# A sixth slot for the ring of gathered expert rows, and half the scratch for GpSimd's transfer descriptors

## The chip, the cores and the metric

The kernel runs on all 8 cores of one Trainium2 chip, the same program on each, with different tokens. The metric is the device time of the slowest core in microseconds (us). All arithmetic is in 32-bit floating point.

## The reference

A decoder trunk of two layers over 512 tokens of width 1024. Layer 0 mixes tokens by differential attention, layer 1 by grouped-query attention in a window of 128 tokens with learned sinks. Each is followed by a PEER channel mixer, which is what this change touches:

```python
q = (xb @ w_query).reshape(Tb, PK_HEADS, 2, PK_KEY_DIM // 2)
sc = jnp.einsum('thcd,hcnd->thcn', q, sub_keys)
s1, i1 = lax.top_k(sc[:, :, 0], K)          # K = 16 of 128 keys, two halves
s2, i2 = lax.top_k(sc[:, :, 1], K)
cand = (s1[..., :, None] + s2[..., None, :]).reshape(Tb, PK_HEADS, K * K)
cidx = (i1[..., :, None] * PK_N_KEYS + i2[..., None, :]).reshape(Tb, PK_HEADS, K * K)
top_s, pos = lax.top_k(cand, K)
eidx = jnp.take_along_axis(cidx, pos, axis=-1)
g = jax.nn.softmax(top_s, axis=-1)
u = u_emb[eidx]
hval = jax.nn.gelu(jnp.einsum('thkd,td->thk', u, xb), approximate=False)
w = (g * hval).astype(xb.dtype)
return jnp.einsum('thk,thkd->td', w, v_emb[eidx])
```

Every token so picks 8 heads x 16 experts out of 16384, and for each needs a row u and a row v of 1024 numbers. Around every mixer stands x <- LayerNorm(alpha*x + f(x)).

## The kernel before

Each core owns 64 tokens and computes for itself what they need: keys and values of layer 0 for all 512 tokens, and the first layer's output for its 64 tokens and the 128 in front of them (192 tokens, 6 blocks of 32), then the second layer for its own 64 (2 blocks of 32). So the PEER mixer runs over 8 blocks (`BLOCKS`), m = 0 to 5 with the first layer's tables and 6 and 7 with the second's.

A block takes 32 steps (`STEPS`). The 128 partitions hold 32 tokens x 4 groups of heads, and a step k treats one expert per partition. The tables u and v are laid side by side in memory, so one indirect DMA fetches for each of the 128 partitions one row of 2048 numbers, 8192 bytes: u in the first half, v in the second. The steps of all blocks, s = 32 m + k, run through one ring of `RING` slots of [128, 2048] in SBUF. One step is a chain across the engines:

- POOL (GpSimd, L517 to L536) waits, at k = 0 and 16, for the indices of the next 16 steps, and from s = `RING` on for the sum of step s - `RING` (`pv_done`, L532), and issues the gather into `ring[s % RING]`; the landing raises `got[s % RING]`.
- VectorE (`dot`, L1322 to L1332) waits for that landing and multiplies u with the token, in place, with the sum over the row as result.
- ScalarE (`weigh`, L1060 to L1072) makes GELU of it on the diagonal of a [128, 32] matrix and multiplies with the gate.
- PE (`sum_experts`, L729 to L739) multiplies this diagonal matrix with v and adds to `accA` over the 32 steps, one product for each quarter of the columns. Each of these 4 products raises `pv_done`, and the fourth frees the slot.

Between the steps every engine does other work in a fixed order that is written out by step numbers (`plan`, L485 and the functions before it): the attention of the later blocks of layer 0, the norms, the queries and scores of the next block (`route`), whose indices VectorE finds by two rounds of maxima, and, during blocks 5 and 6, the whole second layer's attention for the next block. All engines run their instructions in program order, so a stage that waits holds up the steps behind it. `route` writes the indices into one of two buffers (`eidx`); before it overwrites one, from block 2 on, it waits for all slots' `got` up to the block before last (L1267 to L1271).

SP issues the plain loads. The large ones while the gathers run are the weights of the second layer: `sw_w` 5120 KB, `wo1` 4096 KB and `wq` 4096 KB.

Where memory is shared in time, `overlay` (L114) lays groups of tensors over each other. `ring_region` (L146) holds first `da_xh`, `da_xl` and `da_w` (16 + 16 + 8 KB of a partition) and later the ring (5 x 8 KB). [...]

Of the kernel before, what the change touches and what calls it, by code (L numbers as in the profile page):

```python
# [39 lines left out]
BLOCKS0 = Q // TB  # L40
BLOCKS = BLOCKS0 + OWN // TB
A_BLOCKS = WINDOW // TB
RING = 5

NT = T // P
HEADS = 8
# [81 lines left out]
def trunk(nc, a, out):  # L128
# [3 lines left out]
    with ExitStack() as ctx:  # L132
# [5 lines left out]
        def sem(name):  # L138
            return ctx.enter_context(nc.semaphore("ew_" + name))
# [7 lines left out]
                         [("da_xh", [P, C, T], F32R), ("da_xl", [P, C, T], F32R), ("da_w", [P, W_RING, D], F32)],  # L147
                         [("ring", [P, RING, 2 * D], F32)])
        xh, xl, w = region["da_xh"], region["da_xl"], region["da_w"]
        ring = [region["ring"][:, n] for n in range(RING)]  # L150

# [81 lines left out]

        got = [sem(f"got{n}") for n in range(RING)]
        xrep_ready = sem("xrep_ready")
# [73 lines left out]
        def sums_done(steps):  # L309

            return QUARTERS * steps
# [206 lines left out]
        def _(pool):  # L518
            for m in range(BLOCKS):
                for k in range(STEPS):  # L520
# [7 lines left out]
                    if s == 0:  # L528

                        pool.wait_ge(v_done, 2 * NT)  # L530
                    if s >= RING:
                        pool.wait_ge(pv_done, sums_done(s - RING + 1))  # L532
                    pool.indirect_dma_start(  # L533
                        out=ring[s % RING], out_offset=None, in_=a[f"pk_uv{int(m >= BLOCKS0)}"],
                        in_offset=bass.IndirectOffsetOnAxis(ap=eidx[:, m % 2, k:k + 1], axis=0)
# [1109 lines left out]
```

## Time and profile before

| | |
|---|---|
| median of 3 runs | 1090.31 us (1084.37 to 1094.38) |
| the profiled execution | 1083.24 us |
| its span on the slowest core (core 1) | 1081.4 us |
| spans of the 8 cores | 1068.6 to 1081.4 us |
| busy, share of that span | PE 51%, VectorE 61%, ScalarE 40%, GpSimd 28% |
| gathers | 256, first issued at 175.1 us, last at 1057.1 us |
| mean DMA rate over the span | 289 GB/s |

The profile is one execution, seen on its slowest core. Its parts are: busy time of the engines; the span in 40 slices of 27 us, each digit a busy share in tenths; the DMA queues (q0 is GpSimd's, q1 that of the plain loads); the chain of waits that ended last; and groups of instructions by line, with the mean duration of one and the idle time of the engine just ahead of it, put down to what ended it. DVE is VectorE, ACT ScalarE, POOL GpSimd, SP SyncE. "DMA share" in a stretch is the mean busy share of the 16 DMA engines there. The first 175 us, before the first gather, are layer 0's projections and the first block's attention and routing.

### The profile page before, as it was taken

To read this page: it belongs to the slowest core of one execution; us is meant where nothing else is said; L and a number is where in the kernel's file an instruction comes from. 1 tells how busy PE (TensorE), PEld (TensorE's weight loads), DVE (VectorE), ACT (ScalarE), POOL (GpSimd) and SP (SyncE) were. 2 spreads that over 40 slices of the span, in tenths; PEclk is the share of its full clock that TensorE was granted. 3 is DMA by queue.
4 is the path that set the end of the run, shared out by engine and by line. 5 is a ranking of instruction groups with operands and counts; after the bars stand their busy time and mean duration, and the time that the engine had idled before them with its cause. 6 is when DMAs were issued, how large, how long until landed. Compare 5 with 4: busy or idle time off the path is not lost.

```text
span 1081.4 us, 13675 instructions; the slowest of 8 cores (1068.6 to 1081.4 us)
## 1 busy us (share of the span) xinstructions
PE 548.1 (51%) x4994; PEld 264.6 (24%) x4994; DVE 660.3 (61%) x1597; ACT 432.9 (40%) x1019; POOL 306.3 (28%) x263
## 2 busy tenths in 40 slices
PE   4998962465246345446245023383566355633332
PEld 4886731122012112112111000030232122210000
DVE  3666137674686796885386035865556886587434
ACT  3764343355345536365324022252343434433222
POOL 0000002333223333433233024344333432234441
PEclk9999985567566666667566555565566567755555
DMA  6459604999698999999998999999998999999994
GB/s 208 132 183 268 194 1 137 338 315 314 218 312 275 320 327 318 325 339 292 332 340 280 342 329 343 346 312 344 342 339 283 321 335 339 301 330 335 334 338 172
DMA packets 45475, 312.34 MB, mean 289 GB/s; under 512 B 5464, under 2 KB 6360, under 8 KB 11488
## 3 DMA queue, kind: packets, MB, share of 16 engines
q0 software_dynamic: 36864, 268.45, 74.3%
q1 hardware_dynamic: 8544, 43.02, 12.6%
q8 instruction: 39, 0.64, 0.2%
q14 instruction: 28, 0.23, 0.1%
HBM read 311.19 MB, written 0.26 MB: 288 GB/s over the span
## 4 chain that ended last, share of the span: by engine, by line
DMA 34%; DVE 27%; PE 24%; ACT 10%; issue 4%; POOL 0%; SPq 0%; DVEq 0%; POOLq 0%; ACTq 0%
DMA ring<-in_pk_uv,ew_eidx 32%; DVE ring L1331 9%; PE accA L737 6%; PE cb L651 2%; ACT ew_gelu L1067 2%; DMA da_w<-in_da_w 2%; ACT ew_by_token L1099 1%; ACT ew_diag L1071 1%; PE accB L691 1%; DVE ew_stats L1411 1%; PE cb L858 1%; PE cb L611 1%; DVE da_nmax L1366 1%; DVE cb L1361 1%; DVE ew_scratch L1218 1%
## 5 line engine op out<-in xcount | busy, mean ns | idle before, releaser
L533 POOL DMA_INDIRECT ring<-in_pk_uv,ew_eidx x256 | 305.4, 1193 | 751.8 <-PE accA L737 560.1
L737 PE MATMUL accA<-ring,ew_diag 128*32 128x256 f32 x2048 | 246.9, 573 | 473.5 <-ACT ew_diag L1071 473.2
L1331 DVE SCALAR_TENSOR_TENSOR ring<-ring,ew_xrep 128x1024 f32<-128x1024 f32 x256 | 311.1, 1224 | 251.8 <-DMA ring<-in_pk_uv,ew_eidx 249.5
L1067 ACT ACTIVATE ew_gelu<-sel,ew_h 128x32 f32<-128x32 f32 x256 | 82.2, 321 | 444.5 <-DVE ring L1331 443.0
L737 PEld LDWEIGHTS accA<-ring,ew_diag 128*32 128x32 f32 x2048 | 53.6, 134 | 637.9 <-ACT ew_diag L1071 593.2
L1071 ACT ACTIVATE ew_diag<-ew_gelu,ew_gates 128x32 f32<-128x32 f32 x256 | 82.7, 323 | 9.3
L1339 DVE TENSOR_TENSOR da_whl<-da_w,da_whl 128x1024 fp32r<-128x1024 f32 x24 | 29.3, 1221 | 18.9 <-ACT da_whl L937 18.8
L1067 ACT ACT_TABLE_LOAD x27 | 34.6, 1283 | 0.5
L1099 ACT ACTIVATE ew_by_token<-cb 32x256 f32<-32x256 f32 x48 | 18.0, 376 | 40.4 <-PE cb L651 17.5
L937 ACT ACTIVATE da_whl<-da_w 128x1024 fp32r<-128x1024 f32 x24 | 25.4, 1061 | 21.2 <-DMA da_w<-in_da_w 20.9
L570 PE MATMUL accA<-da_xh,da_whl 128*128 128x512 f32 (+1 forms) x64 | 23.7, 371 | 15.5 <-DVE da_xl L1522 13.5
L691 PE MATMUL accB<-ew_wq,ew_xTb 128*32 128x256 f32 x384 | 30.1, 470 | 0.5 <-ACT ew_xTb L1021 0.5
L651 PE MATMUL cb<-da_wo,da_oT 128*32 128x256 f32 x384 | 29.9, 476 | 0.4 <-ACT da_oT L1003 0.4
L571 PE MATMUL accA<-da_xl,da_whl 128*128 128x512 f32 (+1 forms) x64 | 23.6, 368 | 0.0
L572 PE MATMUL accA<-da_xh,da_whl 128*128 128x512 f32 (+1 forms) x64 | 23.3, 365 | 0.0
L1405 DVE SCALAR_TENSOR_TENSOR ew_xB<-ew_xB,ew_by_token 32x1024 f32<-32x1024 f32 x8 | 9.7, 1213 | 21.4 <-ACT ew_by_token L1099 21.3
L572 PE MATMUL accB<-da_xh,da_whl 128*128 128x512 f32 (+1 forms) x64 | 21.2, 332 | 0.0
L571 PE MATMUL accB<-da_xl,da_whl 128*128 128x512 f32 (+1 forms) x64 | 21.2, 332 | 0.0
L570 PE MATMUL accB<-da_xh,da_whl 128*128 128x512 f32 (+1 forms) x64 | 21.2, 332 | 0.0
L963 ACT ACTIVATE da_E<-cb,da_nmax 128x512 f32<-128x512 f32 (+1 forms) x24 | 15.5, 649 | 14.2 <-DVE da_nmax L1367 14.1
L1331 DVE DVE_READ_ACCUMULATOR ring<-ring,ew_xrep 128x1 f32 x256 | 20.9, 82 | 0.0
L1361 DVE TENSOR_TENSOR cb<-cb,da_pad 128x1024 f32<-128x1024 f32 (+1 forms) x12 | 13.7, 1140 | 10.6 <-PE cb L611 10.6
(232 smaller groups left out, 985.8 us busy)
## 6 DMA issues: line engine op xcount, KB each, us to landing
da_w<-in_da_w SPq DMA_DIRECT2D x24, 512.0 KB, 4.5
ew_sw_w<-in_sw_w SPq DMA_DIRECT2D x1, 5120.0 KB, 24.0
da_wo<-in_da_w_o SPq DMA_DIRECT2D x4, 1024.0 KB, 8.2
ring<-in_pk_uv,ew_eidx POOLq DMA_INDIRECT x256, 11.3
ew_wo<-in_sw_w_o SPq DMA_DIRECT2D x1, 4096.0 KB, 41.1
ew_wq<-in_pk_wq SPq DMA_DIRECT2D x1, 4096.0 KB, 46.5
ew_wq<-in_pk_wq SPq DMA_DIRECT2D x1, 3072.0 KB, 12.3
da_x_stage<-in_x_t SPq DMA_DIRECT2D x4, 512.0 KB, 8.2
```

What stands on the lines that cost most here:

```text
L533: pool.indirect_dma_start(out=ring[s % RING], out_offset=None, in_=a[f"pk_uv{int(m >= BLOCKS0)}"], in_offset=bass.IndirectOffsetOnAxis(ap= ...
L570: pe.matmul(part, whl[:, slot, 0, cols], xh[:, c, toks], start=(c == 0), stop=False)
L571: pe.matmul(part, whl[:, slot, 0, cols], xl[:, c, toks], start=False, stop=False)
L572: last = pe.matmul(part, whl[:, slot, 1, cols], xh[:, c, toks], start=False, stop=(c == C - 1))
L651: last = pe.matmul(bank[quad], oT0[:, c], wo[:, c, cols], start=(c == 0), stop=(c == HEADS - 1))
L691: last = pe.matmul(accB[quad, 1, 0:D // QUARTERS], xTb[:, c], wq[:, c, cols], start=(c == 0), stop=(c == C - 1))
L737: pe.matmul(accA[quad, m % 2, 0:D // QUARTERS], diag[:, s % 4], ring[s % RING][:, D:][:, cols], start=(k == 0), stop=(k == STEPS - 1)).the ...
L1067: act.activation(spread[:, s % 4], sel[:], ACT.Gelu, scale=h[:, m % 2, at]).then_inc(gelu_done, 1)
L1071: act.activation(diag[:, s % 4], spread[:, s % 4], ACT.Copy, scale=gates[:, m % 2].rearrange("p a b -> p (a b)")[:, at]).then_inc(diag_rea ...
L1099: last = act.activation(by_token[part, cols], bank[quad, 0:D // QUARTERS], ACT.Copy)
L1331: dve.scalar_tensor_tensor(out=u, in0=u, scalar=1.0, in1=xrep[:, b], op0=ALU.mult, op1=ALU.mult, accum_out=h[:, b, k:k + 1]).then_inc(dot_ ...
L1339: dve.tensor_tensor(whl[:, g % SLOTS, 1], w[:, g % W_RING], whl[:, g % SLOTS, 0].bitcast(F32), ALU.subtract).then_inc(wl_ready, 1)
```

## The change

The ring gets six slots. `RING` stands in every wait that has to do with the ring: POOL's for a free slot, VectorE's for a landing, and the loop ahead of the overwriting of the indices; so all of them follow. `ring_region` grows from 40 to 48 KB of a partition. [...]

```diff
@@ -40,7 +40,7 @@
 BLOCKS0 = Q // TB
 BLOCKS = BLOCKS0 + OWN // TB
 A_BLOCKS = WINDOW // TB
-RING = 5
+RING = 6
 
 NT = T // P
 HEADS = 8
@@ -1631,7 +1631,7 @@
     import numpy as np
     from concourse.bass_utils import run_bass_kernel_spmd
 
-    nc = bacc.Bacc("TRN2", target_bir_lowering=False)
+    nc = bacc.Bacc("TRN2", target_bir_lowering=False, dynamic_dma_scratch_size=8192)
     shared, own = lay_out(np, **{k: np.asarray(v) for k, v in inputs.items()})
     shared = {k: np.ascontiguousarray(v) for k, v in shared.items()}
     own = [{k: np.ascontiguousarray(v) for k, v in mine.items()} for mine in own]
```

## Rows read from the trace of the kernel before

**Rows 1.** The page: span, 40 slices, queues, chain.

```profile
span 1081.4 us, 13675 instructions; the slowest of 8 cores (1068.6 to 1081.4 us)
...
DMA  6459604999698999999998999999998999999994
...
q0 software_dynamic: 36864, 268.45, 74.3%
...
DMA ring<-in_pk_uv,ew_eidx 32%; DVE ring L1331 9%; PE accA L737 6%; PE cb L651 2%; ACT ew_gelu L1067 2%; DMA da_w<-in_da_w 2%; ACT ew_by_token L1099 1%; ACT ew_diag L1071 1%; PE accB L691 1%; DVE ew_stats L1411 1%; PE cb L858 1%; PE cb L611 1%; DVE da_nmax L1366 1%; DVE cb L1361 1%; DVE ew_scratch L1218 1%
```

**Rows 2.** The page, groups: busy, mean ns of one, idle before it and its releaser.

```profile
L533 POOL DMA_INDIRECT ring<-in_pk_uv,ew_eidx x256 | 305.4, 1193 | 751.8 <-PE accA L737 560.1
...
L1331 DVE SCALAR_TENSOR_TENSOR ring<-ring,ew_xrep 128x1024 f32<-128x1024 f32 x256 | 311.1, 1224 | 251.8 <-DMA ring<-in_pk_uv,ew_eidx 249.5
```

**Rows 3.** The gather's line L533 over the whole span: issues, waits, landing.

```profile
L533 POOL DMA_INDIRECT ring<-in_pk_uv,ew_eidx x256: 932/938/2017, 175.1 to 1057.1; - x128
...
  PE accA L737: 560.1, 225
  DVE ew_eidx L1318: 173.5, 1
...
DMA to landing us min/median/max: 5.8/11.3/43.0
```

**Rows 4.** Stretches: length, busy us of each engine, clock, DMA share, GB/s.

```profile
183.00:1068.00 885.00, 407.34 (x4083) 155.57 (x4087) 564.84 (x1407) 343.90 (x856) 300.41 (x251) 0.60 0.96 320
1012.00:1066.00 54.00, 19.45 (x144) 3.63 (x144) 21.19 (x35) 11.30 (x35) 22.00 (x16) 0.50 1.00 342
276.00:300.00 24.00, 7.68 (x60) 2.35 (x64) 16.74 (x59) 6.04 (x15) 6.34 (x6) 0.50 0.65 200
516.00:528.00 12.00, 3.71 (x68) 1.27 (x60) 3.77 (x6) 6.87 (x15) 4.11 (x4) 0.64 1.08 378
```

**Rows 5.** Stretches as in rows 4, the seven dips.

```profile
324.00:336.00 12.00, 8.69 (x68) 3.26 (x72) 9.23 (x15) 6.09 (x17) 4.60 (x5) 0.50 0.67 204
348.00:360.00 12.00, 8.36 (x120) 4.15 (x116) 8.14 (x32) 4.54 (x14) 5.78 (x6) 0.76 0.92 309
480.00:492.00 12.00, 5.57 (x44) 1.69 (x44) 9.58 (x18) 9.59 (x20) 3.57 (x4) 0.50 0.86 290
564.00:588.00 24.00, 10.06 (x88) 3.77 (x92) 20.36 (x50) 8.45 (x21) 10.02 (x8) 0.53 0.86 292
708.00:720.00 12.00, 10.55 (x55) 4.05 (x54) 8.82 (x20) 6.83 (x14) 5.34 (x6) 0.50 0.93 302
804.00:840.00 36.00, 26.17 (x252) 12.65 (x250) 17.37 (x29) 14.26 (x38) 11.95 (x10) 0.66 0.86 302
912.00:936.00 24.00, 16.21 (x154) 7.70 (x154) 12.82 (x20) 9.37 (x22) 7.22 (x7) 0.71 0.91 321
```

**Rows 6.** L533 landings from 1012 to 1068 us, then 804 to 840 us.

```profile
DMA to landing us min/median/max: 11.2/11.9/12.3
...
DMA to landing us min/median/max: 5.8/7.7/8.5
```

**Rows 7.** Timeline of POOL and VectorE: start, duration, instruction, idle before it.

```profile
180.27 0.93 POOL L533 DMA_INDIRECT ring<-in_pk_uv,ew_eidx  x1 [0.27 <-issue]
187.16 1.89 POOL L533 DMA_INDIRECT ring<-in_pk_uv,ew_eidx  x1 [5.96 <-PE accA L737]
...
286.68 0.17 DVE L1272 CAST ew_eidx<-ew_eidf 128x16 uint32<-128x16 f32 x1
...
287.12 1.67 POOL L533 DMA_INDIRECT ring<-in_pk_uv,ew_eidx  x1 [13.87 <-PE accA L737]
...
828.92 1.92 POOL L533 DMA_INDIRECT ring<-in_pk_uv,ew_eidx  x1 [4.12 <-PE accA L737]
...
825.11 1.20 DVE L1331 SCALAR_TENSOR_TENSOR ring<-ring,ew_xrep 128x1024 f32<-128x1024 f32 x1
...
837.49 1.23 DVE L1331 SCALAR_TENSOR_TENSOR ring<-ring,ew_xrep 128x1024 f32<-128x1024 f32 x1 [4.02 <-DMA ring<-in_pk_uv,ew_eidx]
```

## The prediction

> **What bounds the kernel now.** I began with the page. The digits of the DMA row are almost all 9 behind the first quarter [rows 1]: the core's 16 DMA engines, not a compute engine, are what is full. What fills them is queue q0, the gathers: 268.45 MB and 74.3% of their time over the whole span. And the chain that ended last gives 32% of the span to their landing, more than to any other line [rows 1]. The groups by line then show who waits for whom around the ring of expert rows: POOL, which issues the gathers, sits idle 560.1 us for PE's sum (L737), that is for a slot to come free, and VectorE's dot (L1331) sits idle 249.5 us for a landing [rows 2]. A full ring and late landings together mean that the transfers are the limit most of the time. What the view of the gather's line adds: 173.5 us were spent on the first indices, before any gather, and the median landing comes 11.3 us after the issue [rows 3].
>
> The question is how much of the time the transfers are not the limit. The stretches say it [rows 4]. From 183 to 1068 us, where the gathers run, the DMA engines are 0.96 busy and move 320 GB/s. From 1012 to 1066 us, where nothing but gathers, dots and sums is left, they are 1.00 busy at 342 GB/s: one gather, 268.45/256 = 1.049 MB, every 3.07 us. There landings take 11.2 to 12.3 us [rows 6], so about 11.9/3.07 = 3.9 gathers are in flight; the fifth slot is the one that is being read. That is a queue that never runs dry, and another slot there only lengthens the landing.
>
> Idle DMA time in the long stretch is 885 x 0.04 = 35.4 us. Of it 24 x 0.35 = 8.4 us lie at 276 to 300 us, at the start of block 1 [rows 4]. The idle time there is put down to PE, but PE's sum had freed the slot earlier: POOL starts at 287.12, just behind the copy of the indices at 286.68 [rows 7]; it is the indices that are late. Seven dips are different [rows 5]: there VectorE and PE are held up by attention or routing work, slots are freed late, POOL waits for PE, and the queue is short. In the longest, 804 to 840 us, a gather lands 7.7 us after its issue, not 11.9 [rows 6]. What this costs is seen one by one in the timelines [rows 7]: VectorE finds its data there at 825.11 (no wait), but the gather issued only at 828.92, 4.12 us after POOL could have gone on, keeps the dot at 837.49 waiting 4.02 us.
>
> **The change, part by part.** It removes no instruction of any engine's work.
>
> First, the sixth slot. Each gather's wait moves from the sum five steps back to the sum six steps back. In a steady stretch this buys nothing: 342 GB/s stay 342 GB/s, and the landing becomes 11.9 + 3.07 = about 15 us. In a dip the queue enters with one more gather in it, so the engines run dry up to 3.07 us later, or less where the dip is shorter. From rows 5, idle share by length, capped at 3.07: 324 us, 0.33 x 12 = 4.0, counts 3.07; 348 us, 0.08 x 12 = 0.96; 480 us, 0.14 x 12 = 1.68; 564 us, 0.14 x 24 = 3.4, counts 3.07; 708 us, 0.07 x 12 = 0.84; 804 us, 0.14 x 36 = 5.0, counts 3.07; 912 us, 0.09 x 24 = 2.16. The sum is 14.9 us. A transfer that comes earlier helps only if VectorE would have waited for it at the end of the dip; the 4.02 us in [rows 7] say that it does, at 804. The gap at 276 us is the indices' and stays whole.
>
> Against this stands that dips are partly made good today: at 516 to 528 us the core moved 378 GB/s, above its steady 342 [rows 4]. [...] I take a tenth of the 14.9 off: 13.4 us.
>
> [...]
>
> Bounds of this term. Below: 0, if the end of each dip is set by VectorE's own work and not by landings. Above: all idle time but that of the indices, 35.4 - 8.4 = 27 us; and farther, if the low rate itself comes from short queues, (1 - 320/342) x 885 = 57 us less (1 - 200/342) x 24 = 10 us, so 47 us. I take 13: the dips' own rows are nearest. It will more likely be more than less, since the 9 us of idle time outside these windows may also yield something.
>
> Second, GpSimd's descriptor scratch is halved to 8192 bytes of a partition. No row shows how much of it is used. What the rows show: a gather is 36864/256 = 144 packets, 9 for each of 16 DMA engines [rows 1], and five gathers have been in flight together, since five are issued back to back at 175 to 181 us and the sixth waits for PE, not for room [rows 7]. So the full scratch holds at least 5 gathers, and half of it surely 2.5; above that it is open. The duration of one issue instruction, mean 1193 ns, median 938, maximum 2017 [rows 2, 3], shows no wait of the kind that a full scratch would give. The cost taken is 0; if it is not, see the third rival.
>
> [...]
>
> Third, small things. Before the first index of blocks 2 to 7 VectorE waits for each slot's semaphore; there will be six waits for five, 6 more in all, satisfied long before; between 0 and the 0.27 us that POOL's sequencer takes between two issues without a wait [rows 7], so 1.6 us at most, behind which only the copy of indices stands. I take 0. Nothing is put in front of SP's queue, and POOL's keeps its order; the first sixth gather can go at 181.5 instead of 187.16 [rows 7], into a stretch in which the queue is full anyway. ScalarE and PE wait for the same events as before. [...]
>
> **Sum.** The profiled execution took 1083.24 us (span 1081.4) and would take 1083.2 - 13 = 1070. The median of the runs shown, 1090.31, lies 7 us above it; on that scale the forecast is 1090.3 - 13 = 1077 us, -1.2%.
>
> **Rivals.**
>
> A: *the transfers are hidden anyway.* VectorE is 17.37 of 36 us busy in the longest dip and waits for PE and ScalarE in most of the rest; data that come 3 us earlier then only wait. [...] For: 0.96 busy leaves little, and the steady stretches gain nothing. Against: the 249.5 us wait for landings and the 4.02 us one after the dip. Time: 0 to 8 us less, about 1086.
>
> B: *more than the cap.* With few gathers in flight a landing costs 7.7 us [rows 6], so two in flight give only one per 3.85 us; the lost rate, not only the idle share, comes back. Half of the 47 us is 24: 1066.
>
> C, slower: *the halved scratch holds back POOL.* Its place is L533, which would wait for old descriptors instead of for PE. It decides from the point where fewer than three gathers fit: three in flight at 7.7 us still give one per 2.6 us, two give one per 3.85 us against (1057.1 - 175.1)/255 = 3.46 now [rows 3], so +0.39 x 255 = +100 us, 1190 us. For: nothing in the trace. Against: five fit now, so two and a half would have to be all that is left.
>
> D: *the sixth slot is never filled*, because indices come at the last moment: at each block start the gather could go one step earlier than the indices allow. This is so at 287 [rows 7]. Against it as a rule: 225 of POOL's waits, 560.1 us, ended with PE's sum [rows 3], and there are only 15 such block halves. Time 1090.
>
> **How the numbers follow.** Forecast (gain of 8 to 20 us) 0.50, B 0.13, A 0.25, D 0.04, C 0.04, and 0.04 for other losses of a few us, as small loads of SP that land later behind a longer gather queue. About 1% (10.9 us) is what a measurement of this kernel can tell from no change. Of the forecast case most lies beyond it (0.43), and all of B: faster 0.56; A, D and the rest of the forecast case are within it: 0.36; C and the other losses are slower: 0.08. The forecast case alone would be 1070 to 1083. The range takes in B's middle and beyond at one end, and at the other no change with the 4 us by which the runs shown exceed their median: 1058 to 1094.
>
> **What would show it.** In the profile after: the landing median near 14 us and 15 in the last stretch, at the same 342 GB/s; the DMA share of the long stretch at 0.97 to 0.98, its rate near 325; POOL's wait for PE still the largest; VectorE's wait for landings smaller by about the gain; the dip at 804 with fewer idle microseconds, that of the indices at 276 unchanged. A is shown by dips that are shallower while VectorE's dots after them come no earlier; C by L533 instructions much longer than 2 us or waits of POOL that PE does not end. The prediction is wrong if the landings lengthen and the end does not move, or if the steady rate falls under 342.

## The result: 0.9% faster, and the profile after

| | before | after |
|---|---|---|
| median, 20 runs each | 1093.74 us (1084.37 to 1112.54) | 1083.37 us (1078.80 to 1088.32) |
| ratio | | 0.9909, 95% interval 0.9891 to 0.9927 |
| the profiled execution's span | 1081.4 us | 1077.0 us |

The kernel gains 1093.74 x (1 - 0.9909) = 10.0 us. The ratio compares only runs in which no half of the chip ran at a lower granted clock. The two profiled executions lie closer together, 4.4 us on their slowest cores: the one before was faster than each of the 20 timed runs, the one after is their fastest. The page of the kernel after, in the parts that answer to [rows 1] and [rows 2] (span, 40 slices, q0, chain, groups of instructions):

```profile
span 1077.0 us, 13675 instructions; the slowest of 8 cores (1061.7 to 1077.0 us)
...
DMA  6449602999699999999999999999999899889994
...
q0 software_dynamic: 36864, 268.45, 74.3%
...
DMA ring<-in_pk_uv,ew_eidx 32%; DVE ring L1331 8%; PE accA L737 6%; DMA da_w<-in_da_w 3%; ACT ew_by_token L1099 2%; ACT ew_gelu L1067 2%; ACT ew_diag L1071 1%; PE accB L691 1%; PE cb L651 1%; PE cb L858 1%; DVE ew_stats L1411 1%; PE cb L869 1%; ACT L1067 1%; POOL ring L533 1%; ACT L963 1%
...
L533 POOL DMA_INDIRECT ring<-in_pk_uv,ew_eidx x256 | 294.3, 1149 | 757.9 <-PE accA L737 562.0
...
L1331 DVE SCALAR_TENSOR_TENSOR ring<-ring,ew_xrep 128x1024 f32<-128x1024 f32 x256 | 310.0, 1223 | 212.8 <-DMA ring<-in_pk_uv,ew_eidx 211.0
```

VectorE's idle time for landings (L1331) falls from 249.5 to 211.0 us, and POOL's longest wait is still the one for PE, 562.0 us after 560.1. The stretches, in the columns of [rows 4]:

```profile
183.00:1063.00 880.00, 409.75 (x4079) 157.99 (x4079) 566.88 (x1412) 342.81 (x857) 290.53 (x253) 0.60 0.97 324
1008.00:1062.00 54.00, 19.44 (x148) 3.61 (x144) 22.72 (x37) 11.57 (x36) 21.71 (x15) 0.50 0.99 357
276.00:300.00 24.00, 6.79 (x50) 1.57 (x50) 17.18 (x69) 8.87 (x20) 6.35 (x6) 0.50 0.62 215
852.00:864.00 12.00, 3.64 (x32) 0.60 (x24) 11.00 (x42) 2.31 (x8) 5.24 (x5) 0.50 0.79 251
960.00:972.00 12.00, 3.25 (x24) 0.61 (x24) 11.42 (x44) 2.03 (x7) 5.25 (x5) 0.50 0.74 227
```

The long stretch moves 324 GB/s in place of 320, at 0.97 in place of 0.96. The gap at 276 us is as deep as before (0.62, and 0.65 before). But two stretches that were at 1.00 before, 852 to 864 and 960 to 972 us, have new gaps: 0.79 and 0.74. The seven stretches of [rows 5], at the same times:

```profile
324.00:336.00 12.00, 7.35 (x60) 2.67 (x60) 10.14 (x21) 8.23 (x20) 4.91 (x4) 0.50 0.96 321
348.00:360.00 12.00, 8.79 (x116) 4.19 (x116) 7.48 (x26) 4.66 (x14) 4.76 (x5) 0.65 0.97 315
480.00:492.00 12.00, 5.38 (x44) 1.69 (x44) 9.76 (x19) 9.78 (x20) 3.77 (x4) 0.50 0.92 304
564.00:588.00 24.00, 13.59 (x136) 5.43 (x136) 17.82 (x41) 9.99 (x24) 8.12 (x8) 0.56 0.97 334
708.00:720.00 12.00, 9.19 (x78) 6.09 (x74) 5.63 (x10) 7.27 (x15) 5.30 (x6) 0.86 0.98 332
804.00:840.00 36.00, 24.34 (x282) 10.40 (x282) 19.96 (x34) 16.20 (x40) 12.28 (x12) 0.72 0.98 313
912.00:936.00 24.00, 15.78 (x147) 6.90 (x150) 14.67 (x24) 9.27 (x23) 5.85 (x6) 0.64 0.79 264
```

Six of the seven are shallower (0.67 is now 0.96, 0.86 is 0.92 and 0.97, the longest 0.98); the last, at 912, is deeper. The landings of core 4 (the slowest core's trace has none), over the whole span and from 1000 to 1050 us; three other cores have medians of 12.5 to 13.1 and of 14.9 to 15.4 us:

```profile
DMA to landing us min/median/max: 5.7/13.1/43.3
...
DMA to landing us min/median/max: 14.2/15.2/16.4
```

### The profile page after: what moved, and what is told of

The parts are those of the page before. It is cut to its first block, busy times and chain, and to the rows that moved or that the text cites. A ratio compares the mean times of both kernels' runs of the same rounds, so it can differ in the third digit from the quotient of the medians.

```text
span 1077.0 us, 13675 instructions; the slowest of 8 cores (1061.7 to 1077.0 us)
## 1 busy us (share of the span) xinstructions
PE 552.0 (51%) x4994; PEld 267.0 (25%) x4994; DVE 659.2 (61%) x1597; ACT 431.4 (40%) x1019; POOL 295.1 (27%) x263
## 4 chain that ended last, share of the span: by engine, by line
DMA 34%; PE 25%; DVE 25%; ACT 11%; issue 4%; POOL 1%; SPq 0%; POOLq 0%; ACTq 0%; DVEq 0%
DMA ring<-in_pk_uv,ew_eidx 32%; DVE ring L1331 8%; PE accA L737 6%; DMA da_w<-in_da_w 3%; ACT ew_by_token L1099 2%; ACT ew_gelu L1067 2%; ACT ew_diag L1071 1%; PE accB L691 1%; PE cb L651 1%; PE cb L858 1%; DVE ew_stats L1411 1%; PE cb L869 1%; ACT L1067 1%; POOL ring L533 1%; ACT L963 1%
## 5 line engine op out<-in xcount | busy, mean ns | idle before, releaser
L533 POOL DMA_INDIRECT ring<-in_pk_uv,ew_eidx x256 | 294.3, 1149 | 757.9 <-PE accA L737 562.0
L737 PE MATMUL accA<-ring,ew_diag 128*32 128x256 f32 x2048 | 247.4, 574 | 463.9 <-ACT ew_diag L1071 460.4
L1331 DVE SCALAR_TENSOR_TENSOR ring<-ring,ew_xrep 128x1024 f32<-128x1024 f32 x256 | 310.0, 1223 | 212.8 <-DMA ring<-in_pk_uv,ew_eidx 211.0
L691 PE MATMUL accB<-ew_wq,ew_xTb 128*32 128x256 f32 x384 | 32.6, 500 | 0.5 <-ACT ew_xTb L1021 0.5
L1213 DVE MAX8 ew_top<-ew_sc 128x8 f32<-128x128 f32 x32 | 7.8, 284 | 24.5 <-ACT ew_sc L1042 24.5
L1331 DVE DVE_READ_ACCUMULATOR ring<-ring,ew_xrep 128x1 f32 x256 | 20.8, 81 | 0.0
```

The source lines that it names most:

```text
L533: pool.indirect_dma_start(out=ring[s % RING], out_offset=None, in_=a[f"pk_uv{int(m >= BLOCKS0)}"], in_offset=bass.IndirectOffsetOnAxis(ap= ...
L691: last = pe.matmul(accB[quad, 1, 0:D // QUARTERS], xTb[:, c], wq[:, c, cols], start=(c == 0), stop=(c == C - 1))
L737: pe.matmul(accA[quad, m % 2, 0:D // QUARTERS], diag[:, s % 4], ring[s % RING][:, D:][:, cols], start=(k == 0), stop=(k == STEPS - 1)).the ...
L1331: dve.scalar_tensor_tensor(out=u, in0=u, scalar=1.0, in1=xrep[:, b], op0=ALU.mult, op1=ALU.mult, accum_out=h[:, b, k:k + 1]).then_inc(dot_ ...
```

## Where the expected gain went

Six of the seven dips were nearly filled: their idle transfer time fell from 15.8 to 3.5 us. Yet most of what VectorE no longer waited for landings came back as waits elsewhere. VectorE's waits on core 1 (total us, times, longest), before and then after:

```profile
DVE ew_xB L1405 <- ACT ew_by_token L1099: 21.3, 5, 6.6
...
DVE ew_o L1511 <- PE cb L838: 12.5, 2, 7.2
DVE ew_top L1213 <- ACT ew_sc L1042: 10.7, 4, 7.7
...
DVE da_rinv L1373 <- ACT da_E L963: 5.8, 4, 4.1
```

```profile
DVE ew_top L1213 <- ACT ew_sc L1042: 24.5, 6, 7.8
DVE ew_xB L1405 <- ACT ew_by_token L1099: 23.4, 5, 7.7
...
DVE ew_o L1511 <- PE cb L838: 14.4, 2, 7.9
DVE da_rinv L1373 <- ACT da_E L963: 12.1, 5, 4.1
```

L1213 is the first instruction of the routing, the maximum over the scores of the next block: 10.7 us of waiting have become 24.5. The others are waits for ScalarE and PE in the norms and the two attentions; together the four grew by 24.1 us, while the wait for landings fell by 38.5. Such totals differ from one execution to the next: in a second one of the kernel with six slots (below) the wait for landings is 228.7 us on core 1, so it fell by 20.8, and the four have grown by 16.9. The reading is the same in both.

The timeline in block 5 shows how. Before, behind the 4.02 us wait at 837.49 [rows 7], two more dots waited; here is the second of them, and the start of the routing:

```profile
844.24 1.23 DVE L1331 SCALAR_TENSOR_TENSOR ring<-ring,ew_xrep 128x1024 f32<-128x1024 f32 x1 [2.40 <-DMA ring<-in_pk_uv,ew_eidx]
...
845.39 0.48 DVE L1213 MAX8 ew_top<-ew_sc 128x8 f32<-128x128 f32 x2
```

After, the same three dots and the routing:

```profile
828.09 1.21 DVE L1331 SCALAR_TENSOR_TENSOR ring<-ring,ew_xrep 128x1024 f32<-128x1024 f32 x1
...
832.03 1.23 DVE L1331 SCALAR_TENSOR_TENSOR ring<-ring,ew_xrep 128x1024 f32<-128x1024 f32 x1 [2.72 <-DMA ring<-in_pk_uv,ew_eidx]
...
835.30 1.23 DVE L1331 SCALAR_TENSOR_TENSOR ring<-ring,ew_xrep 128x1024 f32<-128x1024 f32 x1 [2.03 <-DMA ring<-in_pk_uv,ew_eidx]
...
839.86 0.49 DVE L1213 MAX8 ew_top<-ew_sc 128x8 f32<-128x128 f32 x2 [3.33 <-ACT ew_sc L1042]
```

Before, the dot at 844.24 waited 2.40 us for its rows, and the scores were there when it was done. Block 5 starts 5.7 us earlier after the change, by what the blocks in front of it gained. These three dots come 9.4, 8.6 and 8.9 us earlier, so they win over 3 us more. But then the scores are not there, VectorE waits 3.33 us for them, and the routing comes 5.5 us earlier: what was won inside the block is lost again. POOL, on the other side, has used its slots up sooner and stands at the end of block 5's indices:

```profile
841.46 0.94 POOL L533 DMA_INDIRECT ring<-in_pk_uv,ew_eidx  x1 [0.95 <-PE accA L737]
852.77 0.94 POOL L533 DMA_INDIRECT ring<-in_pk_uv,ew_eidx  x1 [10.37 <-PE accA L737]
...
852.32 0.17 DVE L1272 CAST ew_eidx<-ew_eidf 128x16 uint32<-128x16 f32 x1
```

The 10.37 us are booked to PE, but the sum that frees this slot ends at 845.4; it is the index copy that ends just ahead of 852.77. That is the new gap of the transfers at 852. These indices came last before the change too:

```profile
858.26 0.94 POOL L533 DMA_INDIRECT ring<-in_pk_uv,ew_eidx  x1 [6.00 <-PE accA L737]
...
857.82 0.17 DVE L1272 CAST ew_eidx<-ew_eidf 128x16 uint32<-128x16 f32 x1
```

So before the change POOL stood 6.0 us at the starts of blocks 6 and 7 on every core, its issue just behind the index copy. The transfers did not yet run dry there (1.00 busy); with six slots the waits are 9.8 to 10.4 us, and they do.

The clearest account is the time from the start of the first dot of a block to that of the next (block 7: to the start of its last dot), in us, mean of the 8 cores' traces of one profiled execution each. The lines "only the scratch" and "6 slots, again" are experiments below that repeat the kernel with five and with six slots; against the lines above them they show how much a block differs from one execution to the next, up to 1.5 us:

| block | 0 | 1 | 2 | 3 | 4 | 5 | 6 | 7 | sum |
|---|---|---|---|---|---|---|---|---|---|
| 4 slots | 113.6 | 116.0 | 110.8 | 150.6 | 104.6 | 112.3 | 111.2 | 98.3 | 917.4 |
| before, 5 slots | 108.3 | 109.4 | 103.1 | 146.9 | 100.5 | 107.7 | 109.0 | 94.5 | 879.4 |
| 5 slots, only the scratch | 108.2 | 109.0 | 102.6 | 145.4 | 100.7 | 107.4 | 109.5 | 94.1 | 877.0 |
| after, 6 slots | 108.3 | 107.3 | 99.6 | 145.9 | 101.6 | 106.8 | 109.1 | 93.8 | 872.4 |
| 6 slots, again | 108.6 | 107.6 | 100.1 | 146.3 | 101.8 | 107.5 | 109.3 | 95.1 | 876.4 |
| 7 slots | 108.7 | 107.1 | 97.7 | 146.1 | 101.9 | 107.0 | 109.8 | 94.1 | 872.4 |
| 6 slots, kept indices | 102.0 | 106.9 | 100.0 | 144.8 | 101.0 | 107.0 | 109.7 | 91.4 | 862.8 |
| 5 slots, half gathers | 96.9 | 107.0 | 96.6 | 126.2 | 80.1 | 107.1 | 109.3 | 65.0 | 788.2 |

Most of the gain is in blocks 1 and 2, 5.6 of 7.0 us, and these two are shorter in both executions with six slots than in both with five. In the other blocks the change is not larger than the differences between executions, but for block 4, which is about 1.1 us longer in both. The 7.0 us themselves are those of one pair of executions; the 10.0 us are those of the timed runs.

The last line is the experiment that explains it (below): with half the bytes per gather, blocks 1, 5 and 6 still take 107.0, 107.1 and 109.3 us. That is the time of the engines' own chain there, and before the change these blocks stood at 109.4, 107.7 and 109.0 already. Blocks 3 and 4 are the opposite case. The transfers are 0.97 and 0.99 busy in them before the change (mean of the 8 cores), 0.99 after it, and into block 3 fall the loads of the second layer's weights: from 504 to 651 us core 1 moves 47.9 MB, of which 14.7 are those of q1. There the bytes set the time (with half of them the two take 126.2 and 80.1 us for 146.9 and 100.5), and a slot adds none. Blocks 1 and 2 lie between: 0.95 and 0.96 busy before, 0.97 and 0.99 after.

## The experiments

Two theories. **The forecast's**: a slot is worth up to one gather's time, 3.07 us, in every stretch in which the transfers run dry. **The chain's**: a slot is worth something only where a block takes longer than the engines' own chain; elsewhere the wait only moves, to scores or to indices. (This is a condition, not a price: blocks 3, 4 and 7 are far above their chain and gain 1.0 us at most.) Beside them the question whether the scratch does anything.

**The scratch alone.** Five slots.

```diff
-    nc = bacc.Bacc("TRN2", target_bir_lowering=False)
+    nc = bacc.Bacc("TRN2", target_bir_lowering=False, dynamic_dma_scratch_size=8192)
```

> Five slots as before, but only 8192 bytes of descriptor scratch. The theory (the whole gain comes from the slot, the scratch is never full): the same time as before, ratio 1.000 within 0.3%, the same dips at 324, 804 and 912 us, the landing median still 11.3 us. The rival (a smaller scratch costs something that the sixth slot's gain hid): slower by a few us, with issue instructions of L533 above 1193 ns in the mean or waits of POOL that PE does not end.

Measured: 1084.5 us beside 1084.69 us, ratio 0.9994 (0.9959 to 1.0029). Mean issue instruction 1158 ns. What is compared is the builder's argument of 8192 bytes with none; that it halves the scratch is the forecast's word, and no run shows the size without it. The argument costs nothing that can be seen, at most 0.3%, and the gain is the slot's.

**Four slots.**

```diff
-RING = 5
+RING = 4
```

> Four slots, scratch as before. The theory of dips (a slot counts once for every stretch in which the queue runs dry): each of the seven dips becomes up to 3.07 us deeper, 21 us, and new ones open where the fifth slot just covered a late sum, so 20 to 35 us slower, ratio 1.018 to 1.032; in the steady stretch at the end three gathers are in flight and 3 x 3.07 = 9.2 us is above the 7.7 us that a landing takes in a short queue, so its rate stays at about 342 GB/s. The rival (a slot always gives the same, as the change's 10 us): 1.009. A second rival (the queue length sets the rate everywhere): the steady stretch falls well below 342 GB/s and the kernel is over 60 us slower.

Measured: ratio 1.0357 (1.0315 to 1.0399), 38.7 us more. The steady stretch kept its rate, 345 GB/s, with landings of 9.0 us (a stretch at the end of core 0, and the landings of core 4 from 1040 to 1090 us):

```profile
1050.00:1104.00 54.00, 18.84 (x144) 3.43 (x136) 22.25 (x36) 10.96 (x35) 23.14 (x17) 0.50 0.99 345
...
DMA to landing us min/median/max: 8.1/9.0/10.3
```

So the fifth slot is worth four times the sixth, and more than the 20 to 35 us that I expected; every block is longer, also those that the sixth slot leaves alone (5 by 4.6, 6 by 2.2 us). The rival of a fixed value per slot falls, and so does the second, of a rate that the queue's length sets everywhere.

**Kept indices, with five and with six slots.** The first 16 gathers of blocks 1, 6 and 7 take block 0's first indices.

```diff
+EARLY = (1, 6, 7)
...
-                    elif k % K == 0:
+                    elif k % K == 0 and not (k == 0 and m in EARLY):
                         pool.wait_ge(idx_ready, HH * m + k // K + 2)
...
-                        in_offset=bass.IndirectOffsetOnAxis(ap=eidx[:, m % 2, k:k + 1], axis=0)
+                        in_offset=bass.IndirectOffsetOnAxis(
+                            ap=kept[:, k:k + 1] if m in EARLY and k < K else eidx[:, m % 2, k:k + 1], axis=0)
```

> Five slots; at the starts of blocks 1, 6 and 7 the first 16 gathers use a kept copy of block 0's first indices, so that they need not wait for the new ones (the tokens of these steps get other experts' rows, of the same size). The theory: before the change only the start of block 1 was held up by indices (8.4 us of idle transfers at 276 to 300 us), so 4 to 8 us faster, ratio 0.993 to 0.996. The rival (indices held up nothing that VectorE would not have held up anyway): 1.000.

> The changed kernel (six slots, 8192 bytes of scratch) with the same kept copy of indices at the starts of blocks 1, 6 and 7. The theory (the sixth slot's gain was partly eaten by waits for indices, which after the change leave the transfers idle by 0.21 x 12 = 2.5 us at 852 and 0.26 x 12 = 3.1 us at 960 and 0.38 x 24 = 9.1 us at 276): 10 to 15 us faster than the changed kernel, ratio to before about 0.978. The rival (the gain was limited by the rate of the transfers, so that the idle time is only moved): the same distance from the five-slot kernel with kept indices as the change has from before, 0.991, so about 0.985 of before.

Measured: 0.9943 (0.9910 to 0.9977) with five slots, as the theory had it, and 0.9830 (0.9789 to 0.9871) with six, nearer to the rival's 0.985 than to the theory's 0.978. The late indices cost 0.6% before the change and about 0.8% after it. Their three stretches with six slots are filled:

```profile
276.00:300.00 24.00, 13.00 (x134) 4.44 (x130) 20.86 (x68) 7.93 (x26) 8.50 (x7) 0.64 1.00 328
852.00:864.00 12.00, 3.18 (x27) 1.32 (x24) 11.14 (x22) 5.00 (x11) 3.19 (x4) 0.50 0.99 316
960.00:972.00 12.00, 5.11 (x40) 0.84 (x32) 11.55 (x28) 6.73 (x16) 4.73 (x5) 0.50 1.00 322
```

But look at the blocks: the gain lies in block 0 (102.0 for 108.3) and block 7 (91.4 for 93.8). Blocks 5 and 6 are not shorter at all. With the indices out of the way the sixth slot gives 0.9830/0.9943 = 0.9886, and 0.9909 with them. That is a difference of 0.2%, less than the 0.3 and 0.4% by which 0.9943 and 0.9830 are uncertain. So the gap at 852 is real but stands in a block that could not end sooner anyway. The theory that indices had eaten the gain holds for a small part at most. The expectation for five slots was wrong in saying that only the start of block 1 was held up by indices; those of 6 and 7 were too (above), but cost no time there.

**The change again, seven slots, and a later routing**, on one chip.

```diff
-RING = 5
+RING = 7
...
-    nc = bacc.Bacc("TRN2", target_bir_lowering=False)
+    nc = bacc.Bacc("TRN2", target_bir_lowering=False, dynamic_dma_scratch_size=1536)
```

(with `ew_o` laid over `ew_k_cross`, for 1 KB), and, with six and with five slots,

```diff
-                parts.append(route_plan(engine, m + 1, [{part: k + 2 + hh * ROUTE_PARTS + part for part in
+                parts.append(route_plan(engine, m + 1, [{part: k + 3 + hh * ROUTE_PARTS + part for part in
...
-                parts.append(route_plan(engine, m + 1, [{0: 25, 1: 26, 2: 27, 3: 27, 4: 28, 5: 28}, {0: 29, 1: 30}], 23))
+                parts.append(route_plan(engine, m + 1, [{0: 26, 1: 26, 2: 27, 3: 27, 4: 28, 5: 28}, {0: 29, 1: 30}], 23))
```

> The changed kernel once more, on the same chip as the next three, so that they can be set against it. Both theories: ratio 0.991, as in its first comparison.

> Seven slots, with 1536 bytes of descriptor scratch and the second layer's head outputs laid over a buffer that is free by then. The theory of the plan's waits (behind the sixth slot VectorE's dots come early to the places where the next block's scores are not there yet, and wait there instead of for landings): the seventh gives little, 0 to 4 us beyond the sixth, ratio 0.988 to 0.991, with VectorE's wait for the scores (L1213) at 25 us or more. The theory that I forecast by (a slot counts once in each dip): the seventh fills what is left of the longest dips, 4 to 8 us more, ratio 0.984 to 0.987. If the scratch of 1536 bytes is too small for 7 gathers of 9 packets per DMA engine, the issue instructions of L533 grow longer than 2 us.

> Six slots, and VectorE's first part of the routing one step later (one more dot stands ahead of it), in blocks 1 to 4 all parts one step later, in blocks 5 and 6 the first part alone. The theory of the plan's waits: the wait for scores (24.5 us after the change, 10.7 before) falls by 5 to 13 us, since a dot of 1.2 us and the wait for its landing fill it, and the kernel is 2 to 7 us faster than with six slots alone, ratio 0.985 to 0.989. The rival (the wait is only where an unavoidable delay of the chain of attention shows): the wait falls, the landings' wait grows by as much, and the ratio stays 0.991.

> Five slots with the same later routing parts. The theory: with five slots the scores are waited for by only 10.7 us, 7.7 of them before the first block where nothing was moved, so nothing is to be had, 0.998 to 1.003. The rival (the later plan is better in itself): as much faster as with six slots.

Measured: six slots 0.9893 (0.9862 to 0.9924), which confirms the result; seven 0.9882 (0.9853 to 0.9910); six with the later routing 0.9885 (0.9857 to 0.9912); five with it 1.0064 (1.0040 to 1.0089).

In the time, the seventh slot gives nothing that can be told from nothing, and 1536 bytes of scratch cost nothing that shows (median issue instruction 946 ns, and 11.3 us of POOL's waits that no other engine ends). The forecast's theory had 0.984 to 0.987; the interval reaches down to 0.9853, so the time alone does not exclude it. The blocks speak against it: block 2 is about 2 us shorter (97.7, with 96.6 in the line of the half gathers), and blocks 3 to 6, where the theory had the rest of the longest dips to fill, are not. VectorE's wait for scores is 27.1 us, as the chain's theory had it. With the later routing the wait for scores fell as expected. On core 1, with six slots again, and then with the later routing:

```profile
DVE ring L1331 <- DMA ring<-in_pk_uv,ew_eidx: 228.7, 113, 12.4
...
DVE ew_top L1213 <- ACT ew_sc L1042: 20.3, 5, 7.5
```

```profile
DVE ring L1331 <- DMA ring<-in_pk_uv,ew_eidx: 229.0, 117, 13.5
...
DVE ew_top L1213 <- ACT ew_sc L1042: 9.3, 3, 7.6
```

but the time is the same. So the rival of that run was right on the time: the wait for scores shows where the chain is late, it is not what makes it late. That the wait for landings grows by as much, as the rival also had it, is not shown: it is 229.0 beside 228.7 us. With five slots the later routing costs 0.6%, which neither theory had. Why is open; it may be that five slots have no row in store to cover a release that comes one dot later.

**Indices of block 1 earlier**, six slots.

```diff
-                parts.append(route_plan(engine, 1, [{0: 27, 1: 28, 2: 29, 3: 29, 4: 30, 5: 31}], 25))
+                parts.append(route_plan(engine, 1, [{0: 26, 1: 27, 2: 27, 3: 28, 4: 28, 5: 29}], 25))
```

> Six slots, and in block 0 VectorE finds the first 16 indices of block 1 earlier: the parts of that routing stand at steps 26, 27, 27, 28, 28, 29 instead of 27 to 31, so that at least two dots fewer stand ahead of the index copy. The theory (what the kept indices gained, 6 us of them in block 0, was the wait for indices that come late there, and it can be had with the real ones): block 0 is 3 to 5 us shorter, ratio to before 0.985 to 0.987. The rival (VectorE is busy without a gap in that stretch, so that only the order of its work changes): block 0 as long as before, 108 us, ratio 0.990.

Measured: 1077.34 us beside 1091.86, ratio 0.9860 (0.9829 to 0.9891). Block 0 takes 105.6 us, 2.7 less than with six slots alone, a little under the 3 to 5 us expected; the share of the transfers in the gap at its end, on core 1, is 0.80 for 0.62:

```profile
276.00:300.00 24.00, 11.50 (x94) 3.93 (x98) 20.78 (x72) 8.99 (x21) 7.75 (x7) 0.50 0.80 257
```

Its interval overlaps with that of the change (0.9893 in the second comparison), so the step beyond it is shown by the block's length more than by the time. It is the fastest version here that leaves nothing out.

**Half gathers, with five and with six slots.** Only u is fetched, v is left out, and the sums use the product in its place.

```diff
-                        out=ring[s % RING], out_offset=None, in_=a[f"pk_uv{int(m >= BLOCKS0)}"],
+                        out=ring[s % RING][:, 0:D], out_offset=None, in_=a[f"pk_u{int(m >= BLOCKS0)}"],
...
-                              ring[s % RING][:, D:][:, cols], start=(k == 0), stop=(k == STEPS - 1)
+                              ring[s % RING][:, cols], start=(k == 0), stop=(k == STEPS - 1)
```

> Five slots, and each gather fetches only u, 4096 bytes of a partition instead of 8192; the sums use the product u x in its place, so v is left out. All other work of the engines is the same. What is left is the time of the engines' own chain. The theory (blocks 0 to 2 and 5 to 6 are held by VectorE, PE and ScalarE as much as by transfers, the rest by transfers): blocks 5 and 6, 107.7 and 109.0 us before, stay above 95 us, while blocks 3, 4 and 7 fall by a third or more; in all 150 to 220 us less. The rival (the transfers are the limit everywhere): all blocks shrink alike, to under 80 us, over 280 us less.

> Six slots with 8192 bytes of scratch, and gathers of half the size as in the kernel before this one (v left out). Here the queue is never the limit. Both theories: no difference to five slots with half gathers, under 0.3%; if the sixth slot still gains 1%, its gain is not in the transfers at all but in looser coupling of the engines.

Measured: 995.29 us, ratio 0.9111 (0.9061 to 0.9161), with five slots; 978.62 us, 0.8960 (0.8923 to 0.8996), with six. The long stretch with five slots:

```profile
183.00:973.00 790.00, 400.80 (x4063) 156.88 (x4063) 560.86 (x1407) 340.51 (x854) 278.02 (x252) 0.63 0.61 189
```

Half the bytes take only 97 us away, less than either theory had, and the transfers are then 0.61 busy. Against the kernel before, block 1 is 2.4 us shorter and blocks 5 and 6 are within 0.6 us of where they were; blocks 2 and 0 fell by 6.5 and 11.4 us, blocks 3, 4 and 7 by 14, 20 and 31%, where a third or more was expected. So the kernel is held by two things in turns, and the table of blocks says which is which.

With half gathers the sixth slot still gives 0.8960/0.9111 = 0.9834. It does so in block 3 (118.8 for 126.2), block 7 (60.0 for 65.0) and block 4 (78.8 for 80.1), where the full gathers had left it next to nothing. With five slots a gather lands there 5.4 to 6.3 us (medians of four cores, 890 to 950 us) after its issue. With some 3.1 us from the start of a dot to the end of its sum (core 0 with five slots: 937.79 to 940.86 us), a slot is in use for about 9 us, so by this estimate five slots cannot turn faster than once in 1.8 us and six in 1.5; block 7 took 65.0/32 = 2.0 and 60.0/32 = 1.9 us per step. The expectation had put the queue out of the question too early. It also named another reading of such a gain, a looser coupling of the engines; no run here tells the two apart.

**Six slots with 512 bytes of scratch.**

```diff
-dynamic_dma_scratch_size=8192)
+dynamic_dma_scratch_size=512)
```

> Six slots with only 512 bytes of a partition for the descriptors. It looks for the point from which the scratch decides: 8192 bytes held six gathers and 1536 held seven at no cost, so a gather takes at most 1536/7 = 219 bytes, and 512 surely hold two, perhaps all. If the scratch holds only three, as few as in the kernel with four slots in its steady stretch: 3 to 4% slower, with waits of POOL that PE does not end or issue instructions longer than 3 us. If two: 8% and more. If it is not full: 0.991, as with 8192 bytes.

Measured: 1088.18 us, ratio 0.9981 (0.9950 to 1.0011), so 0.7 to 0.9% slower than the same kernel with 8192 bytes (0.9909 and 0.9893). POOL's waits and issues over the span, and its issues and landings in the stretch at the end:

```profile
POOL ring L533 <- issue: 291.7, 135, 14.8
POOL ring L533 <- PE accA L737: 226.3, 117, 7.0
...
L533 POOL DMA_INDIRECT ring<-in_pk_uv,ew_eidx x256: 937/1567/2414, 179.0 to 1066.3; - x128
...
L533 POOL DMA_INDIRECT ring<-in_pk_uv,ew_eidx x17: 1566/1567/1581, 1013.1 to 1063.7; - x17
...
DMA to landing us min/median/max: 7.9/9.1/9.8
```

Here the scratch decides. 135 of POOL's waits, 291.7 us, end with no event of another engine (36, 19.1 us, with 8192 bytes). The median issue instruction of the whole span takes 1567 ns and not 938; at the end, where the kernel before has 936 at least and 1470 in the median, the difference is that none is short any more (1566 at least). A gather lands after 9.1 us: 9.1/3.07 = 3 in flight, not 5. As an estimate from these three, a gather takes at most 512/3 = 171 bytes of the scratch, under the 219 of the expectation.

The expectation for three in flight, 3 to 4% slower as with four slots, missed. Both kernels have three gathers in flight in the steady stretch (9.0 and 9.1 us to a landing), yet four slots take 1.0357 and this takes 0.9981. So most of what the ring is worth here is not the number of transfers under way. What is left to differ is the number of rows that can have landed and wait while VectorE and PE are held up; that this is the reason is argued from these two runs and not measured by itself.

## Why the prediction was right, and where it was wrong

The forecast was 13 us less, 1077 us by a median of 1090.31; measured are 10.0 us less, 1083.37 by a median of 1093.74. The range held the time. "Faster by over 1%" got 0.56 and "within 1%" 0.36: the result, 0.9%, is just on the other side of that line, so the likelier of the two did not come.

- *The transfers bound the steady stretches; a slot gives nothing there but longer landings.* Right: 15.2 us at the end (forecast 15), blocks 4 and 7 within 1.1 us of before. Over all gathers the median was 13.1, not 14. The rate did not fall with the deeper queue: on core 1 the three stretches of 12 us from 1008 to 1044 moved 340, 335 and 344 GB/s; the 357 above come from the last gathers, 376 GB/s from 1044 to 1056. The DMA share of the long stretch (0.97) and its rate (324) came as forecast.
- *Each dip gives up to 3.07 us.* This is the step that failed, in its places more than in its sum. Set by blocks (dips at 324 and 348 are in block 1, and so on):

| block | 1 | 2 | 3 | 4 | 5 | 6 | 0 and 7 | sum |
|---|---|---|---|---|---|---|---|---|
| credited | 4.0 | 1.7 | 3.1 | 0.8 | 3.1 | 2.2 | 0 | 14.9 |
| came | 2.1 | 3.5 | 1.0 | -1.1 | 0.9 | -0.1 | 0.7 | 7.0 |

 Blocks 5 and 6 were credited with 5.2 us and gave 0.8. I took the 4.02 us wait for a landing behind the dip [rows 7] as proof that VectorE would use an earlier row. It did, for three dots; then it reached the routing, whose scores come from the chain of attention and were not there. I asked who waits for the landing, and not what the same engine waits for next. Rival A named this with 0.25, and it is what happened in blocks 5 and 6. Blocks 3 and 4 were credited with 3.9 us and gave nothing together: 247.4 us before, 247.5 after. Their dips were filled (0.86 to 0.97, 0.93 to 0.98), but in blocks that their bytes hold, and the 1.0 us of block 3 is less than its difference between the two executions with five slots (146.9 and 145.4). Why filling those dips brought no time, and why block 4 became 1.1 us longer, is open.
- *Blocks 1 and 2*: credited 5.7, came 5.6. That the sum fits is luck: block 1 gave half of its credit, block 2 twice its own. In block 1 the 2.1 us are nearly all that its chain leaves (109.4 down to 107.3, with 107.0 as the chain's own time).
- *A tenth off the 14.9 us.* No run shows this term: the forecast took it from one stretch above the steady rate, and no run had the cores' transfers apart. What the runs showed in its place: in that stretch, 516 to 528 us, each of the eight cores of the kernel before moved 320 to 378 GB/s, so that none stood idle for another, and of the 14.9 us credited 7.0 came.
- *The gap at 276 us stays.* Right, 0.62 after 0.65. But that a deeper queue makes new gaps of this kind, at 852 and 960 us, was rival D with 0.04. What I set against it, 225 waits that ended with PE's sum, could not tell: waits for the indices are booked to PE as well, and the trace before had 6.0 us of them at the starts of blocks 6 and 7.
- *The descriptor scratch costs nothing.* Right, by the first experiment; its point of decision lies between 1536 bytes (seven slots, 11.3 us of POOL's waits that no other engine ends) and 512 (six slots, 291.7 us). The price that rival C put on three gathers in flight, none, was nearer to the 0.7 to 0.9% than the 3 to 4% of my later expectation.
- *VectorE's wait for landings falls by about the gain.* Wrong: by 38.5 us on core 1 in one execution and 20.8 in another, most of which turned into other waits.

## What to carry to other kernels

Before another buffer is paid for, find the time of each stage with the transfer made cheap: where it stays (here blocks 5 and 6, 107.1 and 109.3 us with half the bytes), the stage is held by its engines' chain, and a buffer there only moves the wait (that for scores grew from 10.7 to 24.5 us). A dip in the transfers with a wait for data behind it is no gain yet; follow the engine on to its next wait. Ask it of the transfers as well: where they were full, as in blocks 3 and 4 (0.97 and 0.99 busy), one more buffer added nothing (247.4 us before, 247.5 after). And where a deeper queue lets transfers run ahead, what names their addresses (here the indices) must run ahead too: POOL's waits for them at the starts of blocks 6 and 7 were 6.0 us before and 9.8 to 10.4 after.

## What the runs showed that I had not expected

- Two kernels with three gathers in flight differ by 3.8%: four slots 1123.35 us (ratio 1.0357), six slots with 512 bytes of scratch 1088.18 us (0.9981).
- A full descriptor scratch (512 bytes) showed in the profile: issue instructions with a median of 1567 ns for 938 over the span, and POOL's waits that no other engine ends, 291.7 us for 19.1.
- A gather of half the bytes lands 5.4 to 6.3 us after its issue, where a full one in a short queue took 7.7 us [rows 6]: half the bytes took away 1.4 to 2.3 us, and not half of the landing.
